# Branch products of the second block from split operands, low parts on GpSimd, and the attention's scores one unit further ahead with a third probability buffer

### What is the reference?

```python
def second_block(x, ...):
    h = rms_norm_2(x, norm1_g[l])
    proj = h @ w_in[l] + b_in[l]           # q, k, v of three attentions, and gates (3 x D_MODEL)
    y_a = fox_attention(...)               # 4 heads of 64
    y_b = dilated_attention(...)           # 6 heads of 64
    y_c = nsa_attention(...)               # 6 heads of 64
    g = jax.nn.sigmoid(gates).reshape(B_, S, 3, D)
    merged = (g[:, :, 0] * (y_a @ w_pa[l]) + g[:, :, 1] * (y_b @ w_pb[l])
              + g[:, :, 2] * (y_c @ w_pc[l]))
    x = x + merged @ w_o[l]
    x = x + conv_ffn(...)
```

### What does the change do?

The branch weights come in halves of 512 output columns, each on its own load. ScalarE makes their high parts and GpSimd their low parts (VectorE for pc); GpSimd splits each 256-token chunk of the attention's outputs; the products become three fp32r products for each chunk. The low parts of h3 to h5 move from VectorE to GpSimd. The scores of unit u+1 stand ahead of the transposes of unit u-1, three probability tiles go round, and the orders on VectorE and ScalarE change to suit. The gated update of the branches goes through PSUM, and the scaling of two-head units is one operation for each head. Cut to its core:

```diff
+BHIGH2 = {2: ("pa", 0), 3: ("pa", 1), 6: ("pb", 0), 7: ("pb", 1), 9: ("pc", 0)}
+YORDER = (0, 1, 2, 4, 3, 5, 6, 7)
+YDONE = (1, 2, 3, 5, 6, 7, 8, 9)
+        def unit_tile(u):
+            n = (u + 1) % 3
+            return pair_at if n == 2 else att[:, n, 0:len(UNITS2[u][1]), :]
+            def branch_weights(br):                                     # SyncE
+                at, size = offs[br]
+                for half in range(2):
+                    if br == "pa":
+                        quarter_used(sp, LI["h2"], 2 * half + 1)
+                    else:
+                        grouped(sp, f"{'pa' if br == 'pb' else 'pb'}{2 * half + 1}")
+                    sp.dma_start(branch_half(br, half, "raw"), wb[:, at + half * size // 2:at + (half + 1) * size // 2]
+                                 ).then_inc(s_bw[half], 16)
             def branch(br, half, t, out):                               # TensorE
-                landed(pe, br)
-                return token(out, t, wtile(br), 512 * half, 512 * (half + 1), yT2[:, c0:c0 + nk, :], nk)
+                pe.wait_ge(s_partl, 2 + branch_count(br, half))
+                w = [branch_half(br, half, kind).rearrange("p (c n) -> p c n", c=nk) for kind in ("high", "low")]
+                for c in range(nk):
+                    pe.wait_ge(s_ya, AH + YORDER.index(c0 + c) + 1)
+                    for k, (i, j) in enumerate(((0, 0), (0, 1), (1, 0))):
+                        mm = pe.matmul(out, (yTh, yTl)[i][:, c0 + c, t * P:(t + 1) * P], w[j][:, c, :],
+                                       start=(c, k) == (0, 0), stop=(c, k) == (nk - 1, 2))
+                return mm
+            unit_scores(0, [])
             for u in range(len(UNITS2) + 1):
                 todo = list(FILL2[u])
-                if u < len(UNITS2):
-                    kind, heads = UNITS2[u]
-                    if kind == "dil":
-                        scores_two(AT2[u], kind, heads[0])
-                        beside_shares(todo.pop(0))
-                        scores_one(AT2[u] + 2, heads[2])
-                    else:
-                        scores_two(AT2[u], kind, heads[0])
-                if len(todo) == 2 or u in (0, len(UNITS2)):
+                if u == 0:
+                    beside_shares(todo.pop(0))
+                if u + 1 < len(UNITS2):
+                    unit_scores(u + 1, todo)
+                if len(todo) > 1:
                     beside_shares(todo.pop(0))
                 if u >= 1:
                     turn_shares(u - 1)
+            exponentials(0)                                             # ScalarE
             for u in range(len(UNITS2) + 1):
-                late = u >= 1 and u < len(UNITS2) and UNITS2[u][0] != "dil"
-                if u >= 1 and not late:
+                if u >= 1:
                     shares_out(u - 1)
-                if u < len(UNITS2):
-                    exponentials(u)
-                if late:
-                    shares_out(u - 1)
+                if u + 1 < len(UNITS2):
+                    exponentials(u + 1)
+                if u == len(UNITS2):
+                    branch_high("pc", 1)
...
+                if u in BHIGH2:
+                    branch_high(*BHIGH2[u])
-            pool.wait_ge(s_ql, 4 * (LH + 6))                            # GpSimd
+            def output_parts2(c, outputs):
+                pool.wait_ge(s_y, AH + outputs)
+                link(nc.gpsimd.tensor_copy(yTh[:, c, :], yT2[:, c, :]))
+                nc.gpsimd.tensor_tensor(yTl[:, c, :], yT2[:, c, :], yTh[:, c, :], ALU.subtract).then_inc(s_ya, 1)
+            done = iter(zip(YORDER, YDONE))
+            for u in range(len(UNITS2) + 1):
+                for _ in range({1: 1, 2: 1, 4: 3, 6: 1, 8: 1, 10: 1}.get(u, 0)):
+                    output_parts2(*next(done))
+                if u in HIGH2:
+                    gate_low(HIGH2[u][0])
+                if u in BHIGH2 and u < 9:
+                    branch_low(*BHIGH2[u])
             def shares(u):                                              # VectorE
-                        each = r[:, 2 * t:2 * t + 2].rearrange("p (g o) -> p g o", o=1)
-                        ins = V.tensor_tensor(a[:, :, lo:hi], a[:, :, lo:hi], each.to_broadcast([P, 2, hi - lo]),
-                                              ALU.mult)
+                        for g in range(2):
+                            ins = V.tensor_scalar(a[:, g, lo:hi], a[:, g, lo:hi], r[:, 2 * t + g:2 * t + g + 1], None,
+                                                  ALU.mult)
             def gated(br, half, t, out):
-                    link(V.scalar_tensor_tensor(mine, mine, 1.0, out, ALU.add, ALU.mult))
-                    V.tensor_tensor(merged2[:, t, at:at + 512], mine, before, ALU.add).then_inc(s_mrg, 1)
+                link(V.scalar_tensor_tensor(out, mine, 1.0, out, ALU.add, ALU.mult))
+                if i == 1:
+                    V.tensor_tensor(mine, out, before, ALU.add).then_inc(s_gv, 1)
+                else:
+                    V.tensor_tensor(merged2[:, t, at:at + 512], out, before, ALU.add).then_inc(s_mrg, 1)
+            maxima(0)
             for u in range(len(UNITS2) + 1):
-                if u >= 1:
-                    shares(u - 1)
+                if u + 1 < len(UNITS2):
+                    maxima(u + 1)
                 if u < len(UNITS2):
-                    maxima(u)
+                    shares(u)
...
-                for n in HIGH2.get(u - 1, ()):
-                    gate_low(n)
+            dve.wait_ge(s_partl, 6)
+            for half in range(2):
+                branch_low("pc", half)
```

More of the change, by code:

```diff
@@ L153 @@
 BRANCH2 = {"pa": (0, 0, 2), "pb": (1, 2, 3), "pc": (2, 5, 3)}
+BHIGH2 = {2: ("pa", 0), 3: ("pa", 1), 6: ("pb", 0), 7: ("pb", 1), 9: ("pc", 0)}
+BRAW = 2048
+YORDER = (0, 1, 2, 4, 3, 5, 6, 7)
+YDONE = (1, 2, 3, 5, 6, 7, 8, 9)
 HALVES = ((0, 0, P), (P, P, T))
@@ L201, in build @@
         big = sb("big", BIG)
+        tenth_at = here()
         tenth = sb("tenth", 3, PIECE // QUAD)
@@ L382, in build, with unit_small @@
         merged2 = part("merged2", place["fmT"][0], NT, D)
+        pair_at = cst[:, CONST0:CONST0 + 2 * SPAN].rearrange("p (g n) -> p g n", g=2)
+        def unit_tile(u):
+            n = (u + 1) % 3
+            return pair_at if n == 2 else att[:, n, 0:len(UNITS2[u][1]), :]
+        def unit_small(u):
+            return small[:, 96 + 16 * (u % 3):112 + 16 * (u % 3)]
         ckw = big[:, place["g2"][0]:place["g2"][0] + 4096].rearrange("p (c n) -> p c n", c=16)
@@ L401, in build @@
         third = nc.alloc_sbuf_tensor_at("third", [P, SLOT], F32R, offset=dring_at)
+        yTh = nc.alloc_sbuf_tensor_at("yTh", [P, 8, T], F32R, offset=finalb_at)
+        yTl = nc.alloc_sbuf_tensor_at("yTl", [P, 8, T], F32R, offset=hn_at)
+        bh2 = nc.alloc_sbuf_tensor_at("bh2", [P, 2, 3 * 512], F32R, offset=tenth_at)
         ft = hflat.rearrange("p (a n) -> p a n", a=4)
@@ L458, in build @@
             sem(n) for n in ("s_vec", "s_half", "s_table", "s_x", "s_brow", "s_final", "s_out"))
-        s_ring = [sem("s_ring0"), sem("s_ring1")]
+        s_bw = [sem("s_branch0"), sem("s_branch1")]
         s_gu = [sem("s_gu0"), sem("s_gu1")]
@@ L472, in build @@
         s_conv, s_convt = sem("s_conv"), sem("s_convt")
-        s_cn, s_ctr, s_cTh, s_cT = (sem(n) for n in ("s_cn", "s_ctr", "s_cTh", "s_cT"))
+        s_cn, s_ctr, s_parth, s_partl = (sem(n) for n in ("s_cn", "s_ctr", "s_parth", "s_partl"))
         s_lf, s_le, s_scan, s_em, s_gte = (sem(n) for n in ("s_lf", "s_le", "s_scan", "s_em", "s_gte"))
@@ L518, in wtile @@
             return ring[:, n % 2, 0:c * m].rearrange("p (c n) -> p c n", c=c)
-        def landed(eng, name):
-            n = NL[name]
-            eng.wait_ge(s_ring[n % 2], 16 * sum(1 for m in range(n % 2, n + 1, 2) if ALL[m][0] not in LI))
         GROUPS = [("misc0", "a"), ("misc1", "a"), ("ckv", "a"), ("kr", "v"), ("qk0", "v"), ("qk1", "v"), ("qk2", "v"),
@@ L594, in quarter_landed, with branch_half, branch_landed, branch_count @@
             eng.wait_ge(s_rq[slot][q], 16 * (before + 1))
+        def branch_half(br, half, kind):
+            size = BRANCH2[br][2] * 512
+            if kind == "high":
+                return bh2[:, half, 0:size]
+            return (wl if kind == "low" else ring)[:, NL[br] % 2, BRAW * half:BRAW * half + size]
+        def branch_landed(eng, br, half):
+            eng.wait_ge(s_bw[half], 16 * (BRANCH2[br][0] + 1))
+        def branch_count(br, half):
+            return 2 * BRANCH2[br][0] + half + 1
         GM = 2
@@ L676, in load_into @@
                 at, size = offs[name]
[L677 to L681, removed]
                 for q in quarters:
@@ L803, in compress_weights @@
                     at += n
+            def branch_weights(br):
[7 more added lines that the diff above has]
+                                 ).then_inc(s_bw[half], 16)
             for name, _, _ in LOADS2:
                 n = NL[name]
+                if name in BRANCH2:
```

(104 more changed lines are left out.)

### What does the profiler show before the change?

How to read it: one execution, slowest core, us unless ns; L and a number is a source line. 1 busy time by engine, 2 the same in 40 slices (tenths; PEclk the granted TensorE clock), 3 DMA queues, 4 the chain that set the end, 5 groups by cost and what they waited for, 6 DMA issues and landing times.

```text
span 986.4 us, 15158 instructions
## 1 busy us (share of the span) xinstructions
PE 944.7 (96%) x6071; PEld 695.7 (71%) x6071; DVE 495.2 (50%) x879; ACT 384.4 (39%) x616; POOL 380.5 (39%) x249
## 2 busy tenths in 40 slices
PE   8999999999999998989898999999999999999997
PEld 4886687777888444533343899776556799999996
DVE  3374174445157632222222713447766288777775
ACT  3453265455333421211121645453552354343342
POOL 3675667454874156253420788830004400000000
PEclk9999999999999999999999999999999999999999
DMA  9998964332898999999999888524323566363611
GB/s 371 411 397 330 354 198 142 110 104 86 298 357 352 384 416 414 409 412 411 413 412 358 305 310 269 138 77 129 107 88 107 191 256 256 136 248 128 244 54 43
DMA packets 50698, 252.08 MB, mean 256 GB/s; under 512 B 10704, under 2 KB 11344, under 8 KB 33744
## 3 DMA queue, kind: packets, MB, share of 16 engines
q1 hardware_dynamic: 44160, 248.10, 66.6%
q0 software_dynamic: 6480, 3.17, 1.1%
HBM read 294.22 MB, written 1.05 MB: 299 GB/s over the span
## 4 chain that ended last, share of the span: by engine, by line
PE 81%; DMA 9%; DVE 4%; ACT 2%; issue 2%; SPq 0%; POOL 0%; DVEq 0%; POOLq 0%; ACTq 0%
PE ps L1016 34%; PE ps L1396 18%; DMA big<-in_pieces_dram 6%; PE ps L1528 3%; PE ps L858 2%; PE ps L1606 2%; PE ps L1557 2%; PE ps L948 2%; PE ps L1137 2%; DMA cst<-in_pieces_dram 2%; DMA big<-in_mod_dram 2%; PE ps L1485 1%; PE ps L1543 1%; PE ps L1621 1%; PE ps L1041 1%
## 5 line engine op out<-in xcount | busy, mean ns | idle before, releaser
L2508 POOL TENSOR_TENSOR wl<-ring,wh 128x1024 fp32r<-128x1024 f32 (+5 forms) x128 | 279.7, 2205 | 215.1 <-ACT wh L1968 209.6
L1968 ACT ACTIVATE wh<-ring 128x1024 fp32r<-128x1024 f32 (+5 forms) x144 | 139.3, 981 | 124.2 <-PE ps L1016 81.2
L1016 PE MATMUL ps<-wh,hTh 128*128 128x512 f32 (+3 forms) x380 | 150.9, 397 | 1.5 <-DVE wl L3443 1.5
L1016 PE MATMUL ps<-wl,hTh 128*128 128x512 f32 (+3 forms) x380 | 145.8, 384 | 0.0
L1016 PE MATMUL ps<-wh,hTl 128*128 128x512 f32 (+3 forms) x348 | 133.5, 384 | 0.0
L1396 PE MATMUL ps<-hTs,wsp 128*128 128x256 f32 x1056 | 128.7, 283 | 0.6 <-DVE wsp L3259 0.6
L1396 PEld LDWEIGHTS ps<-hTs,wsp 128*128 128x128 f32 x1056 | 128.1, 192 | 1.5 <-DVE wsp L3259 0.8
L2500 POOL TENSOR_TENSOR small<-small 128x2 f32<-128x2 f32 (+2 forms) x7 | 5.3, 759 | 259.4 <-DVE small L3592 192.7
L1016 PEld LDWEIGHTS ps<-wh,hTh 128*128 128x128 f32 x380 | 71.4, 188 | 25.4 <-issue 10.0
L1016 PEld LDWEIGHTS ps<-wl,hTh 128*128 128x128 f32 x380 | 71.6, 188 | 12.5
L1016 PEld LDWEIGHTS ps<-wh,hTl 128*128 128x128 f32 x348 | 65.4, 188 | 13.0
(11 more groups left out here) (539 smaller groups left out, 1708.1 us busy)
## 6 DMA issues: line engine op xcount, KB each, us to landing
big<-in_pieces_dram SPq DMA_DIRECT2D x34, 2048.0 KB, 20.2
ring<-in_wa_dram SPq DMA_DIRECT2D x64, 512.0 KB, 4.5
big<-in_mod_dram SPq DMA_DIRECT2D x11, 2048.0 KB, 12.5
ring<-in_ffn_dram SPq DMA_DIRECT2D x11, 2048.0 KB, 8.9
ring<-in_wb_dram SPq DMA_DIRECT2D x40, 512.0 KB, 3.8
dring<-in_ffn_dram SPq DMA_DIRECT2D x11, 1024.0 KB, 4.9
tenth<-in_pieces_dram SPq DMA_DIRECT2D x8, 1024.0 KB, 16.5
ring<-in_wb_dram SPq DMA_DIRECT2D x12, 384.0 KB, 5.9
```

The costliest lines, as they stand in the source:

```text
L1016: mm = pe.matmul(out, x[i], y[j], start=(p, c, k) == (0, 0, 0), stop=(c, k) == (KD - 1, 2), skip_group_check=True)
L1968: nc.scalar.activation(quarter(name, q, "high"), quarter(name, q, "raw"), ACT.Copy).then_inc(s_qh, 1)
L2508: nc.gpsimd.tensor_tensor(quarter(name, q, "low"), quarter(name, q, "raw"), quarter(name, q, "high"), ALU.subtract).then_inc(s_ql, 1)
```

### What were the times without the change?

| what | before |
|---|---|
| median of three runs | 988.79 us (988.5 to 991.82) |
| the profiled execution's own time | 988.15 us |
| its span in the profile | 986.4 us |
| TensorE matmul (PE) busy | 944.7 us, 96% |
| VectorE (DVE) busy | 495.2 us, 50% |
| ScalarE (ACT) busy | 384.4 us, 39% |
| GpSimd (POOL) busy | 380.5 us, 39% |
| granted TensorE clock, mean | 0.995 |

### Faster or slower?

Run time went up by 0.6%.

The changed kernel takes 997.37 us (995.84 to 999.88, seven runs) against 990.37 us of the kernel before beside it: the ratio is 1.006, with a 95% interval of 1.0039 to 1.0081. It is slower, by about 7 us. The profiled execution took 997.67 us, with a span of 995.9 us.

The account below looks back on a forecast made before the run. TensorE was taken to set the pace in the second block's attention. From 988.8 us, 6.5 us of products and 3.5 us of waits go and 0.5 us of new waits comes: 979.3 us, range 975.5 to 984.5.

Parts of the forecast that it names:

- The step that failed: In the second block's attention, GpSimd takes over low parts and output splits; 0.5 us of new waits was allowed.
- The product term: In the second block's attention, 32 split branch products save TensorE about 6.5 us (5.4 to 7.4), all on the path.
- The waits: In the second block's attention, scores one unit ahead remove 3.5 of TensorE's 4.6 us of waits on other engines.
- The rival named: Second block's attention: GpSimd's queue late, TensorE waits 2.58 us at six pairs, 15.5 us more, 997.8 us; chance of slower 0.04.

### Why was the prediction wrong?

The forecast was 979.3 us and faster; the kernel took 997.37 us, a ratio of 1.006. **The main cause: GpSimd's long subtractions, which make the low parts, held VectorE's scalings of the attention probabilities and other operations on SBUF, each for up to a whole subtraction of 2.4 us. Behind them in VectorE's order stood the gated update, which reads a branch product out of a PSUM bank and so frees the bank. It came late, and TensorE stood without a bank twice, for 6.2 and 6.3 us, with some 2.4 us more behind each at half the clock.** Three edits, each alone, show it: with the scaling in a form that also writes a row sum, and nothing of GpSimd changed, the kernel took 983.38 us; with GpSimd's low parts of the gate weights in pieces of 256 columns it took 982.74 us; with those low parts back on VectorE, 984.12 us.

- *The step that failed* is the one on GpSimd: it was taken to cost only its own queue, with 0.5 us allowed for low parts that come late. They did not come late; TensorE waited for none of them. What they cost was VectorE's time: the four scalings of a unit went from 1.01 us to 5.23 and 9.43 us. TensorE lost 12.5 us of waits by it and about 2 x 2.4 us to the lower clock, some 17 us, and the measured time lies 18 us above the forecast (16.5 if the forecast is counted from 990.37 us, the median of the kernel before over all seven runs, and not from 988.8).
- *The scalings doubled, and the forecast put that at nothing.* The change made four scalings of two in each two-head unit. With the two put back, and nothing else changed, the kernel took 991.15 us and TensorE's two waits came to 6.4 us: about 6 of the 14 us that either cure on its own brings hang on that number.
- *The product term was right, a little too large.* A branch product from split operands was to save 0.17 to 0.23 us of TensorE's time, 6.5 us in all. With GpSimd's work in pieces, at a clock of 1.00, TensorE's busy time in the stage was 100.81 us against 106.30 before: 5.5 us, at the lower end of the 5.4 to 7.4 that were named.
- *The waits went as forecast.* Scores one unit further ahead were to take away 3.5 us of 4.6, with 0.5 us of new ones. In the kernel with GpSimd's work in pieces TensorE's idle time in the stage fell from 4.71 to 1.77 us, by 2.9. So with the hold cut short the sum of the prediction nearly comes out: the stage is 8.4 us shorter, where 9.5 were forecast.
- *The balance of the stage* closes with these figures. It grew by 9.2 us: 5.5 us less for the products, 8.3 us more of idle time (13.0 against 4.7), and 6.4 us of lower clock (TensorE's busy time of 107.26 us against 100.81). Some 5 of the 6.4 lie behind the two holes. The rest lies mostly in the first 6.2 us of the stage, at a clock of 0.72; the wait of 1.62 us ahead of them stands in the kernel before too, where the clock stayed at 1.00, so this part is not shown to come from the change.
- *The rival named* was GpSimd's queue running late, at 997.8 us. That the time came out beside it is chance, for the reason is another: with VectorE's update put ahead of the normalisation, TensorE's waits moved from the product that needs the bank to the transposes, and the kernel took 992.14 us, which low parts that come late would not allow.
- *What the trace of before had shown already.* At the end of the stage GpSimd's low parts of the output projection run beside VectorE's merge of the branches, and VectorE's additions of two SBUF tensors (L3507 and L3510, the same shape) differ threefold. Timelines of VectorE and GpSimd in the kernel before:

```profile
725.52 0.69 DVE L3507 TENSOR_TENSOR big<-big 128x512 f32<-128x512 f32 x1
...
754.74 2.02 DVE L3510 TENSOR_TENSOR big<-big 128x512 f32<-128x512 f32 x1
...
757.39 2.12 DVE L3510 TENSOR_TENSOR big<-big 128x512 f32<-128x512 f32 x1
```

```profile
753.83 10.70 POOL L2508 TENSOR_TENSOR wl<-ring,wh 128x1024 fp32r<-128x1024 f32 x4 [101.16 <-ACT wh L1968]
```

The additions took 0.69 us with GpSimd idle and 2.02 and 2.12 us beside it. GpSimd's subtractions were longer there as well, 10.70 us for four, so the 2.58 us that the prediction took for one, an average over these and undisturbed ones, contained part of the hold already (in the changed kernel the average was 2.39). The prediction looked at how long GpSimd's new work would take, and not at what stood on VectorE at the same time.

The Trainium skill says as much, on the page SBUF — State Buffer, section "Who interferes with whom": VectorE and GpSimd have one pair of ports in common, whoever is first holds it for its whole instruction, and the scaling by a scalar and the copy (in their two-port modes) and the two-tensor operation with both inputs in SBUF can contend for it, but not the scaling that also writes out its accumulator. The traces agree in each point that they touch: 9.43 us for four scalings beside four subtractions, 5.38 us for two of the two-tensor form, and 0.34 to 0.47 us for one of the form with the sum, in the midst of a subtraction. Whether a copy is held, no run here shows.

### What carries over to other kernels?

Before work is moved to GpSimd, list what VectorE does in the same stretch, by form: in the forms seen here, a scaling, a maximum with a constant or a two-tensor operation on SBUF can wait for a whole GpSimd operation. So count those operations and multiply by the length of one GpSimd operation (here 2.4 us), as an upper bound. Their size does not help: a maximum over 128x4 elements was held for 2.5 us, beside a subtraction of 3.5. Short GpSimd pieces, or a form on VectorE that is not held, keep both engines at work; here either was worth some 14 us. And look at what stands behind the held operation in VectorE's order: here it was the update that frees a PSUM bank, and so the hold became a wait of TensorE.

### What did the runs show of the hardware that was not expected?

Not every VectorE operation was held. In the changed kernel the reciprocal of 128x4 elements between the held operations stayed at 0.18 us, and two row maxima (over 256 and 512 elements a partition) took 1.01 us beside a subtraction of GpSimd, as they do with GpSimd idle. The update's operations, which read or write PSUM, took 0.67 to 0.70 us each at every place.

GpSimd work cut in four costs GpSimd more (four pieces of 0.74 us against 2.39 us) and the kernel less: 982.74 us against 997.37.

The form with the row sum is the slower one by itself and the faster one beside GpSimd. Alone, 128 columns more cost the plain scaling 0.07 us (0.28 to 0.35 us) and the form with the sum 0.13 us (0.34 to 0.47 us), and a read of the sum of 0.08 us comes on top.

How long TensorE idles does not by itself decide whether its clock falls (the figures are means over the 4 to 6 us behind each wait). In the changed kernel, waits of 6.2 and 6.3 us were followed by 0.51 and 0.53 of 2.4 GHz, about the 1.2 GHz level, for 5.4 us each. With the low parts back on VectorE a wait of 1.27 us was followed by 0.57, while one of 1.26 us in the kernel before was followed by 1.00, and with the form with the sum one of 2.40 us by 1.00 as well. The wait of 1.62 us for ScalarE ahead of unit 0's scores, the same in both kernels, was followed by 1.00 in the profile before and by 0.72 in that after. What decides it stays open.
